# A hybrid decoder layer on eight cores: new order of projections and column norm behind FFN1, modulation rows on SP's queue, eleven raw buffers

**Trace summary.** How to read it: one execution, slowest core, us unless ns; L and a number is a source line. 1 busy time by engine, 2 the same in 40 slices (tenths; PEclk the granted TensorE clock), 3 DMA queues, 4 the chain that set the end, 5 groups by cost and what they waited for, 6 DMA issues and landing times.

```text
span 656.1 us, 7270 instructions; the slowest of 8 cores (646.5 to 656.1 us)
## 1 busy us (share of the span) xinstructions
PE 595.6 (91%) x3050; PEld 451.5 (69%) x3050; DVE 318.8 (49%) x463; ACT 167.2 (25%) x195; POOL 74.4 (11%) x116
## 2 busy tenths in 40 slices
PE   0399999999999999999999995899989999699974
PEld 0288888888888888888888994798636774233442
DVE  2688566556646655656341449954063632400003
ACT  4322532313212321322121322312044411200001
POOL 0001011011111101101000009940000000000000
PEclk9999999999999999999999997999979999688887
DMA  8998167776767676666524808234536999999992
GB/s 231 312 306 285 64 192 226 222 209 207 222 204 240 203 216 201 232 201 209 165 76 128 240 5 264 84 113 145 191 95 201 325 351 342 341 349 323 346 339 84
DMA packets 27440, 142.42 MB, mean 217 GB/s; under 512 B 3200, under 2 KB 3584, under 8 KB 17168
## 3 DMA queue, kind: packets, MB, share of 16 engines
q1 hardware_dynamic: 19344, 112.60, 53.4%
q0 software_dynamic: 8064, 29.36, 14.1%
HBM read 141.69 MB, written 0.26 MB: 216 GB/s over the span
## 4 chain that ended last, share of the span: by engine, by line
PE 81%; DVE 8%; DMA 8%; SPq 1%; issue 1%; ACT 1%; DVEq 0%
PE bank L1038 21%; PE bank L1039 21%; PE bank L1040 21%; PE bank L1133 11%; DMA raw<-in_w_stream 5%; DVE tmpA L682 2%; DMA xT<-in_xt 2%; DVE h L689 1%; PE bank L1144 1%; DMA rawy<-in_w_stream 1%; PE bank L1222 1%; PE bank L1188 1%; DVE ada_ring L665 1%; SPq L370 1%; PE bank L1153 1%
## 5 line engine op out<-in xcount | busy, mean ns | idle before, releaser
L1038 PE MATMUL bank<-h,whi_lo 128*128 128x512 f32 (+1 forms) x368 | 138.6, 377 | 11.0 <-DVE h L689 11.0
L1039 PE MATMUL bank<-h,whi_lo 128*128 128x512 f32 (+1 forms) x368 | 137.1, 373 | 0.0
L1040 PE MATMUL bank<-h,raw_lo 128*128 128x512 f32 x288 | 112.0, 389 | 0.0
L694 DVE SCALAR_TENSOR_TENSOR ada_ring<-ada_ring,c_row 128x1024 f32<-128x1024 f32 x56 | 67.6, 1221 | 75.9 <-DMA ada_ring<-in_ada_t 75.8
L652 DVE TENSOR_TENSOR raw_lo<-raw,whi_lo 128x2048 fp32r<-128x2048 f32 (+1 forms) x32 | 71.1, 2223 | 55.2 <-ACT whi_lo L460 55.2
L1038 PEld LDWEIGHTS bank<-h,whi_lo 128*128 128x128 f32 x368 | 70.0, 190 | 26.0 <-issue 7.6
L460 ACT ACTIVATE whi_lo<-raw 128x2048 fp32r<-128x2048 f32 (+1 forms) x32 | 59.5, 1859 | 103.4 <-DMA raw<-in_w_stream 101.0
L1039 PEld LDWEIGHTS bank<-h,whi_lo 128*128 128x128 f32 x368 | 70.1, 191 | 11.9
L1038 PE MATMUL bank<-hid,whi_lo 128*128 128x512 f32 (+1 forms) x220 | 76.4, 347 | 0.0
L1039 PE MATMUL bank<-hid,whi_lo 128*128 128x512 f32 (+1 forms) x220 | 76.2, 347 | 0.0
L1040 PE MATMUL bank<-hid,raw_lo 128*128 128x512 f32 (+1 forms) x220 | 76.2, 347 | 0.0
(11 more groups left out here) (238 smaller groups left out, 751.5 us busy)
## 6 DMA issues: line engine op xcount, KB each, us to landing
raw<-in_w_stream SPq DMA_DIRECT2D x38, 1024.0 KB, 7.7
ada_ring<-in_ada_t POOLq DMA_DIRECT2D x56, 512.0 KB, 5.3
rawx<-in_w_stream SPq DMA_DIRECT2D x9, 1024.0 KB, 11.3
ada_pro<-in_ada_t SPq DMA_DIRECT2D x8, 1024.0 KB, 9.9
rawy<-in_w_stream SPq DMA_DIRECT2D x8, 1024.0 KB, 19.3
whi<-in_w_stream SPq DMA_DIRECT2D x6, 1024.0 KB, 27.9
rawa<-in_w_stream SPq DMA_DIRECT2D x6, 1024.0 KB, 31.4
raw<-in_w_stream SPq DMA_DIRECT2D x7, 768.0 KB, 6.2
```

Of the source, the lines that this page charges most:

```text
L694: return dve.scalar_tensor_tensor(out=w_, in0=w_, scalar=1.0, in1=c_row[:, :], op0=ALU.mult, op1=ALU.mult, accum_out=mod[:, at:at + 1])
L1038: pe.matmul(out_, a[0], b[0], start=first, stop=False)
L1039: pe.matmul(out_, a[0], b[1], start=False, stop=False)
L1040: return pe.matmul(out_, a[1], b[0], start=False, stop=last)
```

**Starting point.**

| what | before |
|---|---|
| time, median of 3 (lowest to highest) | 658.49 us (657.84 to 658.50) |
| the profiled execution: time, span of its slowest core | 657.86 us, 656.1 us |
| spans of the eight cores | 646.5 to 656.1 us |
| TensorE (PE) busy | 595.6 us, 91% |
| VectorE (DVE), ScalarE (ACT), GpSimd (POOL) busy | 318.8, 167.2, 74.4 us |
| DMA | 142.42 MB, mean 217 GB/s |
| rounding a slot on ScalarE (L460), remainder on VectorE (L652) | mean 1859 ns, 2223 ns |
| one modulation sum of 128 x 1024 on VectorE (L694) | mean 1221 ns, 56 of them |
| from issue to landing, in the stretch 180 to 225 us | rows 4.4 us (issued by GpSimd), weights 6.2 us (issued by SP) |

**Reference program.**

```python
mod = silu(c) @ ada_w + ada_b
(sh1, sc1, gt1, sh2, sc2, gt2, sh3, sc3, gt3) = split(mod, 9)
x = x + 0.5 * gt1 * swiglu(modulate(rms_norm(x, norm_ffn1), sh1, sc1), ffn1_w_gate, ffn1_w_up, ffn1_w_down)
x = x + gt2 * hybrid_mixer(modulate(rms_norm(x, norm_mix), sh2, sc2), ...)
x = x + 0.5 * gt3 * swiglu(modulate(rms_norm(x, norm_ffn2), sh3, sc3), ffn2_w_gate, ffn2_w_up, ffn2_w_down)
return rms_norm(x, norm_final)
```

**Modification.**

- The order of work behind FFN1 is written out. Own-token projections of FoX queries and of gate A stand between the FoX keys' two halves, gate B and the dilated queries right behind; the keys and values of all tokens follow with the attention units among them.
- The column norm works on columns of 2 values instead of rows of 256, is spread again by a diagonal matrix and one matmul, and is read from PSUM; own tokens are taken after the first half. GpSimd's mask work waits for the second half, and its remainder of one slot goes to VectorE.
- The modulation rows of FFN1 are issued by SP, between the weight loads, still through a ring of two. In the start x is loaded ahead of the first rows, and scale rows are summed ahead of shift rows.
- Eleven raw buffers instead of eight take the weights behind FFN1, and the buffer that has been free longest is taken next.
- The output projection and FFN2's down projection run through all of k for the first half of the columns, then for the second; the host lays out their weights to match. The own-token norms sum their second half of squares on TensorE and scale halves earlier.
- In FoX scores the two parts of the cumulative row enter in one matmul instead of two.

```diff
-M_FK, M_FVX, M_FQ, M_FVY, M_GA, M_K0, M_QD, M_GA2, M_K12, M_GB, M_V0, M_V12, M_GB2 = 0, 2, 3, 5, 6, 8, 9, 13, 15, 17, 19, 20, 22
+M_FQ, M_GA, M_FK, M_GB, M_FVX, M_QD, M_FVY, M_K0, M_K12, M_V0, M_V12 = 0, 2, 6, 8, 12, 13, 17, 18, 19, 21, 22
...
-KV = (0, 1, M_FVX, M_FVY, M_K0, M_K12, M_K12 + 1, M_V0, M_V12, M_V12 + 1)
+KV = (M_FK, M_FK + 1, M_FVX, M_FVY, M_K0, M_K12, M_K12 + 1, M_V0, M_V12, M_V12 + 1)
+LOADS = (M_FK, M_FK + 1, M_FVX) + tuple(range(M_FK)) + tuple(m for m in range(M_GB, N_POST) if m != M_FVX)
 RAWS1, HIS1 = 3, 3
-MORE_RAW = (17, 18, 27, 33, 34, 35, 36, 37, 38, 39, 40, 41, 42)
+MORE_RAW = (27, 29, 30, 34, 38, 39, 40, 41, 42, 43, 44, 45, 46, 47)
...
-        raw_all = raw_f + raw_x + raw_y + raw_late
+        raw_all = raw_f + raw_x + raw_y + raw_z + raw_late
         after_h1 = (slot_used, 2 * GU_IT)
         h2_used = (slot_used, N_FFN1 + M_V12 + 2)
-        free_late = [(scores_ready, 4), (scores_read, 4), (pv_done, 4)] + [h2_used] * 6 + [(pv_done, 6)] * 4
-        raw_index, raw_free, turns = [], [], [0] * len(raw_all)
-        queue = [(i, None) for i in range(RAWS1)]
-        landed_at = []
-        for n_ in range(N_SLOTS):
-            if n_ < LEAD:
-                raw_index.append(None)
-                raw_free.append(None)
-                landed_at.append(None)
-                continue
-            if N_FFN1 <= n_ < N_FFN1 + 3:
-                i_, free = RAWS1 + n_ - N_FFN1, after_h1
-            elif n_ - N_FFN1 in (6, 7):
-                i_, free = RAWS1 + n_ - N_FFN1 - 3, (slot_used, N_FFN1)
-            elif n_ - N_FFN1 in MORE_RAW:
-                j_ = MORE_RAW.index(n_ - N_FFN1)
-                i_, free = RAWS1 + 5 + j_, free_late[j_]
+        free_late = [(scores_read, 1), (scores_ready, 4), (scores_read, 4), (pv_done, 4)] + [h2_used] * 6 + [(pv_done, 6)] * 4
+        raw_index, raw_free, landed_at, turns = {}, {}, {}, [0] * len(raw_all)
+        ring = [(0, i) for i in range(RAWS1)]
+        for n_ in list(range(LEAD, N_FFN1)) + [N_FFN1 + m for m in LOADS]:
+            m_ = n_ - N_FFN1
+            if m_ in LOADS[:2]:
+                i_, free = RAWS1 + LOADS.index(m_), after_h1
+            elif m_ == M_FVX:
+                i_, free = RAWS1 + 6, None
+            elif m_ == M_FQ:
+                i_, free = RAWS1 + 5, (mod_ready, 1)
+            elif m_ in (M_GA + 2, M_GA + 3):
+                i_, free = RAWS1 + 3 + m_ - M_GA - 2, (slot_used, N_FFN1)
+            elif m_ in MORE_RAW:
+                j_ = MORE_RAW.index(m_)
+                i_, free = RAWS1 + 7 + j_, free_late[j_]
             else:
-                i_, free = queue.pop(0)
+                used, i_ = min(ring)
...
 
             sp.dma_start(c_row[:, :], c_in).then_inc(c_landed, 16)
-            ada_rows(0)
             for k in range(KC):
                 sp.dma_start(xT[:, k, :], xt_in[:, k, :]).then_inc(x_landed[k], 16)
+            for j in (1, 0):
+                sp.dma_start(ada_pro[0][:, j, :], ada_t[j * D:j * D + P, :]).then_inc(first_rows[j], 16)
             for k in range(KC):
                 lead_part(k)
                 if k + 1 < KC:
                     ada_rows(k + 1)
-            for n in range(LEAD, N_FFN1 + 3):
+            def rows(s):
+                if s >= 2:
+                    sp.wait_ge(ada_used, s - 1)
+                else:
+                    sp.wait_ge(pro_summed, KC)
+                sp.dma_start(ada_ring[:, s % 2, :], ada_t[(2 * KC + s) * P:(2 * KC + s + 1) * P, :]).then_inc(ada_landed[s % 2], 16)
+
+            for n in range(LEAD, LEAD + 3):
                 load(n)
+            rows(0)
+            rows(1)
+            for i in range(1, GU_IT):
+                for j in range(5):
+                    rows(5 * i - 3 + j)
+                load(2 * i + 5)
+                load(2 * i + 6)
+            for n in range(2 * GU_IT + 5, N_FFN1):
+                if n - 2 * GU_IT - 5 + 5 * GU_IT - 3 < N_ADA:
+                    rows(n - 2 * GU_IT - 5 + 5 * GU_IT - 3)
+                load(n)
+            for m in LOADS[:7]:
+                load(slot(m))
 
             sp.wait_ge(slot_used, N_FFN1)
             sp.dma_start(const[:, :], const_in).then_inc(const_landed, 16)
             sp.dma_start(sel[:, :], sel_in).then_inc(const_landed, 16)
             sp.dma_start(fbias[:, :], fb_in).then_inc(const_landed, 16)
-            for n in range(N_FFN1 + 3, N_SLOTS):
-                load(n)
...
@@ -389,31 +416,21 @@
 
         @block.gpsimd
         def _(pool):
-            def lo(n):
-
-                pool.wait_ge(*rounded(n))
-                pool.tensor_tensor(lo_of(n), raw_of(n), hi_of(n).bitcast(F32), ALU.subtract).then_inc(split_pool, 1)
-
             pool.wait_ge(gain_ready, 2)
             for k in range(KC):
-                pool.wait_ge(pro_summed, k + 1)
-                pool.tensor_tensor(mod[:, k:k + 1], mod[:, k:k + 1], cols[:, C_B + k:C_B + k + 1], ALU.add)
+                pool.wait_ge(scale_summed, k + 1)
                 pool.tensor_tensor(scale_a[:, 0, k:k + 1], mod[:, KC + k:KC + k + 1], cols[:, C_B + KC + k:C_B + KC + k + 1], ALU.add).then_inc(pro_added, 1)
                 pool.wait_ge(pro_added, k + 1)
-                pool.tensor_tensor(scale_a[:, 0, k:k + 1], scale_a[:, 0, k:k + 1], gain_1[:, k:k + 1], ALU.mult).then_inc(pro_ready, 1)
-            for s in range(N_ADA):
-                if s >= 2:
-                    pool.wait_ge(ada_used, s - 1)
-                pool.dma_start(ada_ring[:, s % 2, :], ada_t[(2 * KC + s) * P:(2 * KC + s + 1) * P, :]).then_inc(ada_landed[s % 2], 16)
-
+                pool.tensor_tensor(scale_a[:, 0, k:k + 1], scale_a[:, 0, k:k + 1], gain_1[:, k:k + 1], ALU.mult).then_inc(scale_ready, 1)
+                pool.wait_ge(pro_summed, k + 1)
+                pool.tensor_tensor(mod[:, k:k + 1], mod[:, k:k + 1], cols[:, C_B + k:C_B + k + 1], ALU.add).then_inc(pro_ready, 1)
             def step(ins):
                 n_step[0] += 1
                 ins.then_inc(pool_chain, 1)
                 pool.wait_ge(pool_chain, n_step[0])
 
...
                 dve.wait_ge(ada_landed[s % 2], 16 * (s // 2 + 1))
                 ada_sum(ada_ring[:, s % 2, :], 2 * KC + s).then_inc(ada_used, 1)
 
-            def pro_sums(k):
-
-                dve.wait_ge(pro_landed[k % len(ada_pro)], 16 * (k // len(ada_pro) + 1))
+            def pro_sum(k, j):
+
                 rows = ada_pro[k % len(ada_pro)]
-                ada_sum(rows[:, 0, :], k)
-                ada_sum(rows[:, 1, :], KC + k).then_inc(pro_summed, 1)
+                if k:
...
             dve.wait_ge(rstd_spread, 1)
             norm_block(0, 0, banks[6][:, :])
-            pro_sums(1)
+            lead_part(0)
             norm_lo(h1, 0, 0)
-            dve.wait_ge(rstd_copied, 1)
             for k in range(1, KC):
-                dve.wait_ge(pro_ready, k + 1)
+                pro_sum(k, 1)
+                pro_sum(k, 0)
+                if k == 1:
+                    dve.wait_ge(rstd_copied, 1)
+                dve.wait_ge(scale_ready, k + 1)
                 norm_block(0, k, tmpB[:, 0, :])
                 lead_part(k)
                 norm_lo(h1, 0, k)
-                if k + 1 < KC:
-                    pro_sums(k + 1)
 
             lo(LEAD)
...
+                variance(1 + e, tail_norm[:, 0, 2 * e:2 * e + 2], banks[6 + e][:, half(1 - e)][:, 0:2])
 
             def tail_rstd(e):
-                rstd_m2(1 + e, n_std[:, half(e)], n_root[:, half(e)], n_work[:, half(e)], n_var[:, half(e)])
-
+                rstd_m2(1 + e, *(tail_norm[:, j, 2 * e:2 * e + 2] for j in (1, 2, 3, 0)))
+                for b in range(2):
+                    t0 = (2 * e + b) * P
+                    ins = dve.tensor_scalar(tmpB[:, 1, t0:t0 + P], ident, tail_norm[:, 1, 2 * e + b:2 * e + b + 1], None, ALU.mult)
+                ins.then_inc(diag_ready, 1)
+                dve.wait_ge(rstd_spread, 2 + e)
+
+            lo(slot(M_FK))
+            lo(slot(M_FK + 1))
             tail_update(0)
             tail_add(0)
-            lo(N_FFN1)
             tail_variance(0)
             tail_rstd(0)
             for k in range(KC + 2):
                 if k >= 2:
                     norm_lo(h2, 1, k - 2, 0)
                 if k < KC:
-                    norm_block(1, k, n_std, 0)
+                    norm_block(1, k, banks[6], 0)
                 if k == 4:
                     tail_update(1)
                 if k == 6:
                     tail_add(1)
+            dve.wait_ge(h_ready, 2 * KC)
+            dve.tensor_tensor(m_own[:, :, :], h2[:, 0, :, 0:OWN].bitcast(F32), h2[:, 1, :, 0:OWN].bitcast(F32), ALU.add).then_inc(own_copied, 1)
             tail_variance(1)
             tail_rstd(1)
             for k in range(KC + 2):
                 if k >= 2:
...
-            lo(slot(M_FVX))
+                    norm_block(1, k, banks[7], 1)
             step(dve.tensor_copy(x_own[:, :, :], xT[:, :, 0:OWN]))
-            dve.wait_ge(h_ready, 3 * KC)
```

(204 more changed lines are left out.)

350 lines of the change are left out of this document (116 added, 234 removed).

**Effect.** The kernel needs nearly the same time, 0.2% less.

The changed kernel takes 656.68 us (median of 20 runs) where the kernel before takes 658.17 us; the ratio is 0.998, 95% interval 0.9971 to 0.999. It is faster by 0.2%, 1.5 us by the medians, where 18 us had been forecast. In the profiled execution the spans of the eight cores are 638.2 to 654.9 us.

The account below looks back on a forecast made before the run. Bounds: TensorE's wait for VectorE's column norm behind FFN1, and the weight stream from 510 us on. 658.5 us less 32 us of gains plus 14 us of FFN1 stall gave 640 us, range 620 to 660.

Parts of the forecast that it names:

- a loop of loads and sums: In FFN1, odd weight loads waiting on VectorE's fifth sum close a loop of about 24 us, against 21.26 us of TensorE per pair.
- 14 us of stall: In FFN1, the loss expected over nine further pairs, less than the sum gives because uncontended transfers land sooner.
- 5 us in hand: In FFN1, the slack that the first pairs were said to have before the loop stalls TensorE: 5 us.
- six slots of own-token projections: Behind FFN1, FQ and GA projections at 1.87 us a slot fill about 11 us of TensorE's wait for the norm.
- the shorter norm: Behind FFN1, shrinking the column norm's row arithmetic, with its 4.64 us step on the chain, should give 5 us more.
- the attention stalls: In the attention part, stalls were to shrink by some 5 us.
- prefetch: Early own products and eleven buffers keep the queue loaded from 390 to 500 us; last stage becomes TensorE-bound, 6 us gained.
- the norms: The last two norms were to shrink by 3 us.
- The start: At the kernel's start, x lands before the first modulation rows, for a gain of 2 us.
- strongest rival: In FFN1, the loop takes 26 us or more, FFN1 stalls 38 us, time is 665 us; chance of slower 0.12.

**Why the prediction was wrong.**

The forecast was 640 us, 18 below before; the measured gain is about 1.5 us. Outside FFN1 the kernel gained 12 us more than forecast (44 us, where 32 had been summed). What failed is the price of the loss in FFN1: a loop of loads and sums was put at 24 us a turn and 14 us of stall, and it took 26.4 us a turn and cost 43 us. Times of stages below are of the slowest core of the profiled executions: FFN1 runs from its first products to the norm's first variance, the mixer from there to the own-token norm ahead of FFN2, and the last stage from there to the end.

**The cause.** The modulation rows' move to SP's queue stretches FFN1 from 316.1 to 359.1 us on the slowest core, and this takes back the 44 us that the rest of the change gives. SP issues in order: in its timeline both weight loads of a pair go out from 200.75 us on, behind five rows that take 15 us. In front of an odd weight load stands a row that waits until VectorE has done the fifth sum of the pair of slots, and VectorE begins that pair with the remainder of the weight loaded before: each load waits for the use of the one ahead. With the rows back on GpSimd the kernel takes 617.38 us against 661.03 us for the kernel before on that chip, and FFN1 315.5 us. With the rows left on SP and the load moved ahead of the fourth and fifth row it takes 647.60 us, beside 646.89 us with the rows on GpSimd on the same chip. The move alone, put into the kernel before, takes 701.38 us against 661.03 us. So it is the order on the queue, not the sharing of the queue or its bandwidth.

**The loop against TensorE's pair.** The prediction found this loop: a weight lands, is rounded, its remainder is made, VectorE does sums, products and the second remainder, a row lands and is summed, and the next odd load goes out. It called the loop about 24 us against TensorE's 21.26 us for a pair of slots. On the slowest core it took 26.4 us on average over ten turns. This step failed, by its sizes. The terms as written add to 24.5 us and not 24. The weight's landing was put at 5.5 us and took 5.35 to 8.80 us, 6.7 on average; the row's was put at 4.0 and took 3.15 to 5.04, 4.3 on average; and a turn has another 0.4 us of issue on SP. That makes 26.4. The medians of the kernel before, 6.2 and 4.4 us, were the better guess, and with them and the issue the loop is 26.0; the prediction went below them. The two loads of a pair now go out together, which may lengthen their landing: between 75 and 330 us its median is 7.5 to 7.7 us on cores 0, 3 and 6, and 4.8 to 6.1 us on these cores where the first load stands ahead of the fourth and fifth row, in a run on another chip.

**From the loop to the stall.** Nine turns, 2.7 us over, less 5 us in hand, is 20 us; the prediction cut this to 14, as uncontended transfers would land sooner, which lowers the landings a second time. The products of nine pairs, from 79.21 to 317.08 us, come 26.4 us apart, 5.2 us over TensorE's pace, and nine times that is 47 us. In the kernel before the same nine pairs (83.40 to 282.11 us) took 198.7 us, 7 us more than at TensorE's pace, so 39 us of the loss arose there. The other 4 us came behind the last pair, where TensorE waits once more for a remainder, 3.9 us. An excess is the difference of two near numbers, and 10% on the loop doubled it. TensorE waited for only 28.0 us of the 43. Most of the rest is its clock: over FFN1 the granted clock was 0.96 on average where it had been 1.00, which is about 14 us of 359, in stretches at the lower level of 1.2 GHz behind some of the waits. There a matmul starts 0.43 us after the one before it, and 0.23 us at full clock.

The stall was smaller on half of the cores. On cores 0, 2, 4 and 7 the products came 25.1 to 25.4 us apart and FFN1 took 343 to 345 us; there a row of the loop landed in 3.3 to 3.5 us on average and on the other four in 4.1 to 4.6, a weight in 6.3 to 6.4 and in 6.4 to 6.7. Why the cores differ stays open.

**The wait behind FFN1.** TensorE's wait for the norm was to be filled by six slots of own-token projections for 11 us, and the shorter norm was to give 5 more. The mixer as a whole became 19.8 us shorter, nearly the 21 us that these two and the attention stalls (5 us) add to, but that is in part luck, as the shares were wrong. With the six slots moved behind the second half of the keys, the mixer grew by only 3 us. A part that the prediction did not name is busy time: TensorE's idle time in the mixer fell by 13.1 us (20.9 to 7.8) and its busy time by 6.7 us (155.2 to 148.5), while its granted clock rose from 0.94 to 0.99. How much of the 6.7 us is the clock and how much the changed matmuls was not tested. The norm itself shrank: from variance to variance it takes 13.4 us where it took 20.0, and from the first variance to the first block 3.4 us where it took 8.4. Most of that is a collision that vanished. In the kernel before, a VectorE step of 0.42 us took 4.63 us while GpSimd made a remainder, in these two rows of its timelines:

```profile
393.47 4.63 DVE L665 TENSOR_TENSOR ada_ring<-ada_ring 128x256 f32<-128x256 f32 x1
```

```profile
393.01 4.81 POOL L395 TENSOR_TENSOR rawx_lo<-rawx,whi_lo 128x2048 fp32r<-128x2048 f32 x1 [78.79 <-ACT whi_lo L460]
```

They end within 0.3 us of each other. The Trainium skill, "SBUF — State Buffer", section "SBUF: two separate sides", says that VectorE and GpSimd share a port pair which one of them locks for its whole instruction while the other blocks; a VectorE instruction with two SBUF inputs takes part in this against a GpSimd one that reads SBUF. These two rows agree with it. The change gave that remainder to VectorE, ahead of the norm, and let GpSimd's masks wait.

**The last stage.** It was to gain 6 us from prefetch and some from the norms; it gained 20.2 us (89.8 to 69.6). With eight instead of eleven buffers circulating it takes 79.6 us instead of 69.4 on core 6, at granted clocks of 0.95 and 0.98 over its first 50 us, and 80.8 instead of 70.7 on core 7, at 0.95 in both. On the second chip the stage with eleven took 72.0 us on average. So three buffers give 8 to 10 us where TensorE has that clock; 3 MB at the 345 GB/s of the saturated stretch are 9 us, an estimate from those stretches. This part was under-sized, because the price was guessed from the wait shown and not from the bytes that lie ready. Before, the stage took 86 to 88 us even on cores at 0.95 or more, so another 6 to 8 us come from elsewhere; the shorter tail, from the first transposition behind the last projection to the end, is 1.5 us of it (9.5 to 8.0 us), and the rest was not tested apart.

**The start** gained 4.2 us, where 2 were forecast.

**The other side.** The prediction named a loop of 26 us or more, 38 us of stall and 665 us as its strongest rival. The loop came so, 26.4 us, and the stall was 5 us larger still, while the gains were 12 us larger than summed. That the time of 656.7 us lies near the forecast's upper bound and not above the kernel before is these two errors offsetting each other, which is luck.

**What to carry to other kernels.**

When two streams share an in-order queue, look for the wait that stands ahead of each load, and follow it back to see whether it depends on the use of the load before: then the loads run one behind the other, as they did here with three buffers in FFN1. Add that loop up with the landing times of the trace as they are, and take the excess over the bound engine as uncertain as the whole loop is, not as its difference suggests. Price a prefetch buffer by its bytes over the saturated rate, but only where the engine would really run out of data at the clock that it is granted.

**What the runs showed of the hardware.**

TensorE's granted clock had a level between its two of 1.2 and 2.4 GHz: 0.81 of full speed for whole stretches in which it was 15 of 15 us busy. On one chip six or more of the eight cores had it from 80 to 190 us, and FFN1 took 331 us there, and 315.5 on cores without it; in the last stage the same level made 82 us of 70. The Trainium skill, "TensorE: Matmul & The Clock Gate", section "Seeing it yourself", describes a current limit that takes a whole die to 13/16 of 2.4 GHz. The level agrees, as 13/16 is 0.81. That a whole die has it does not hold in every stretch here: with the own projections behind the keys, cores 2 and 3 had 1.00 from 80 to 190 us and cores 0 and 1 of the same die 0.81. Nor did every stretch of TensorE work on all cores bring it: in the kernel before, the eight cores ran the 316.1 us of FFN1 at 1.00. Once a kernel is bound by TensorE, such a stretch lengthens it, by 16 us in FFN1 and by 12 in the last stage. Where transfers bound it, it showed little: in the kernel before, the last stage took 85.8 to 88.2 us on the four cores granted 0.95 or more over its first 50 us, and 87.6 to 89.8 us on the four granted 0.80 to 0.82.
